# Two-layer hybrid attention trunk: conditioning products moved between a group's scores and the transposition of the previous group's weights

## The edit

`maps` takes a flag. With it, a pair's products are placed behind the scores of the group and ahead of the transposes of the previous group's weights. Five of the six pairs of layer 0 and three of the four of layer 1 move into a `maps` call; in both layers the last pair stays where it was. No product is added or dropped, and `pair_turn` stays in place.

```diff
-    def maps():
+    def maps(fill=False):
...
         s.extend([("scores", m), ("softmax", m)])
+        if fill:
+            pair()
         s.extend(("probs", v) for v in scored)
         s.append(("softmax", m + 1))
...
     first_half(6)
-    maps()
+    maps(True)
     s.append(("split_lo", 8))
-    pair()
     choice()
...
     first_half(7)
-    maps()
+    maps(True)
     s.append(("split_lo", 9))
-    pair()
     mix()
     choice()
     second_half(7)
     pair_turn()
     s.append(("split_hi", 10))
-    maps()
+    maps(l == 0)
     s.append(("split_lo", 10))
     mix()
     choice()
     first_half(8)
-    if l == 0:
-        pair()
     choice()
     second_half(8)
...
     s.append(("split_hi", 11))
-    maps()
+    maps(True)
     s.append(("split_lo", 11))
     mix()
     choice()
     choice()
     first_half(9)
-    pair()
     second_half(9)
     pair_turn()
     s.append(("split_hi", NI))
     maps()
     mix()
     first_half(10)
-    if l == 0:
-        pair()
-    maps()
+    maps(l == 0)
     s.append(("split_lo", NI))
```

## What the kernel has to compute

```python
for l in range(2):                                   # x is 256 x 1024, float32
    mod = silu(c) @ w_ada[l] + b_ada[l]              # conditioning: 6 x 1024 values
    sh1, sc1, g1, sh2, sc2, g2 = split(mod, 6)
    h = rms_norm(x, norm1_gain[l]) * (1 + sc1) + sh1
    proj = h @ w_in[l]                               # columns of four head groups
    o = concat(diff_attention, moba_attention, forgetting_attention, dsa_attention)
    x = x + g1 * (o @ w_out[l])
    h = rms_norm(x, norm2_gain[l]) * (1 + sc2) + sh2
    x = x + g2 * (conv_glu(h @ w_ffn_up[l]) @ w_ffn_down[l])
return rms_norm(x, final_gain)
```

## Where the time went without the edit

| | |
|---|---|
| median of three runs | 712.32 us (709.55 to 712.62) |
| profiled execution | 708.24 us, of which the span is 706.4 us |
| busy, TensorE matmul | 688.7 us (98%) |
| busy, VectorE | 514.8 us (73%) |
| busy, ScalarE | 407.0 us (58%) |
| share of the chain that ended last | TensorE 85%, VectorE 8%, ScalarE 3%, DMA 2% |

### Its profile

How to read it: one execution, slowest core, us unless ns; L and a number is a source line. 1 busy time by engine, 2 the same in 40 slices (tenths; PEclk the granted TensorE clock), 3 DMA queues, 4 the chain that set the end, 5 groups by cost and what they waited for, 6 DMA issues and landing times.

```text
span 706.4 us, 14484 instructions
## 1 busy us (share of the span) xinstructions
PE 688.7 (98%) x5960; PEld 631.0 (89%) x5960; DVE 514.8 (73%) x944; ACT 407.0 (58%) x674; POOL 122.4 (17%) x95
## 2 busy tenths in 40 slices
PE   8999999999999999999999999999999999999995
PEld 7797898899999999999999888879988888888893
DVE  0565897657888888787767579883689777877776
ACT  2377665734646565646455685673577566655652
POOL 2011013013054535363010010310400000000001
PEclk9999999999999999999999999999999999999998
DMA  8989995655585858587754765656527676555511
GB/s 350 377 249 295 420 383 214 223 196 180 169 308 180 296 182 298 181 296 264 290 177 153 265 252 199 220 199 240 179 74 241 152 259 230 179 179 184 187 47 59
DMA packets 76360, 159.37 MB, mean 226 GB/s; under 512 B 4071, under 2 KB 60168, under 8 KB 67592
## 3 DMA queue, kind: packets, MB, share of 16 engines
q1 hardware_dynamic: 76296, 158.46, 63.8%
HBM read 156.81 MB, written 1.64 MB: 224 GB/s over the span
## 4 chain that ended last, share of the span: by engine, by line
PE 85%; DVE 8%; ACT 3%; DMA 2%; issue 1%; POOL 0%; SPq 0%; POOLq 0%; DVEq 0%
PE bank L981 19%; PE bank L982 18%; PE bank L983 18%; PE bank L1353 11%; PE bank L1355 5%; PE bank L994 4%; DVE w_lo L1748 2%; DMA direct<-in_w_ada 2%; ACT work L1621 1%; PE bank L1027 1%; DVE score L1938 1%; PE bank L1294 1%; PE bank L1137 1%; DVE top L1937 1%; PE bank L1242 1%
## 5 line engine op out<-in xcount | busy, mean ns | idle before, releaser
L1748 DVE TENSOR_TENSOR w_lo<-raw,w_hi 128x2048 fp32r<-128x2048 f32 (+2 forms) x95 | 233.2, 2455 | 68.3 <-ACT w_hi L1467 68.0
L1467 ACT ACTIVATE w_hi<-raw 128x2048 fp32r<-128x2048 f32 (+2 forms) x95 | 179.1, 1887 | 99.7 <-PE bank L983 88.3
L981 PE MATMUL bank<-act_both,w_hi 128*128 128x256 f32 x720 | 206.2, 286 | 0.0
L982 PE MATMUL bank<-act_both,w_hi 128*128 128x256 f32 x720 | 203.7, 283 | 0.0
L983 PE MATMUL bank<-act_both,w_lo 128*128 128x256 f32 x720 | 203.6, 283 | 0.0
L981 PEld LDWEIGHTS bank<-act_both,w_hi 128*128 128x128 f32 x720 | 138.0, 192 | 2.7 <-issue 2.3
L982 PEld LDWEIGHTS bank<-act_both,w_hi 128*128 128x128 f32 x720 | 138.1, 192 | 0.1
L983 PEld LDWEIGHTS bank<-act_both,w_lo 128*128 128x128 f32 x720 | 138.0, 192 | 0.0
L1353 PE MATMUL bank<-act_both,w_hi 128*128 128x512 f32 x320 | 114.0, 400 | 0.0
L1355 PE MATMUL bank<-act_both,w_lo 128*128 128x256 f32 x320 | 89.9, 281 | 0.0
L1353 PEld LDWEIGHTS bank<-act_both,w_hi 128*128 128x128 f32 x320 | 60.1, 188 | 14.8 <-issue 0.2
(11 more groups left out here) (206 smaller groups left out, 1118.1 us busy)
## 6 DMA issues: line engine op xcount, KB each, us to landing
direct<-in_w_ada SPq DMA_DIRECT2D x48, 1024.0 KB, 9.0
raw<-in_w_ffn_up SPq DMA_DIRECT2D x44, 1024.0 KB, 5.1
raw<-in_w_ffn_down SPq DMA_DIRECT2D x22, 1024.0 KB, 4.9
raw<-in_w_in SPq DMA_DIRECT2D x19, 1024.0 KB, 5.3
raw<-in_w_out SPq DMA_DIRECT2D x8, 1024.0 KB, 5.4
raw<-in_w_in SPq DMA_DIRECT2D x2, 984.0 KB, 11.5
bias<-toeplitz SPq DMA_DIRECT2D x4, 384.0 KB, 11.8
xT<-in_x SPq DMA_DIRECT2D x1, 1024.0 KB, 4.9
```

Of the source, the lines that this page charges most:

```text
L981: pe.matmul(dst, lh, rh, start=first, stop=False, skip_group_check=check)
L982: pe.matmul(dst, lh, rl, start=False, stop=False, skip_group_check=check)
L1467: nc.scalar.activation(w_hi[n % RAW][:, 0:cols], raw[n % RAW][:, 0:cols], ACT.Copy).then_inc(hi_done, 1)
L1748: nc.vector.tensor_tensor(w_lo[n % RAW][:, s], raw[n % RAW][:, s], w_hi[n % RAW][:, s].bitcast(F32), ALU.subtract).then_inc(lo_done, 1)
```

## A guess before measuring

TensorE was taken to have work almost without a break where the change acts. Minus 1.4 us, plus 0.5, plus or minus a microsecond in VectorE's queue gave about 0.8 us gained: 711.5 us, range 707.5 to 715.0.

## Measured

Slower: a run takes 0.97% more time than it did.

The changed kernel took 717.08 us in the median of 15 runs, the kernel before 711.05 us beside it. The ratio is 1.0097, with a 95% interval of 1.0080 to 1.0114. That is about 6.9 us slower by the ratio, and 6.0 us by the two medians. The profiled execution of the changed kernel took 719.21 us, with a span of 717.4 us.

What follows compares the result with a forecast made beforehand.

Steps and rivals of the forecast that it cites:

- The step that failed: Layer 1, VectorE's copy of the weights: transposes 1.9 us later may make it wait, but most should be absorbed.
- The queue: VectorE's queue, about 55 us long in layer 1, met by TensorE again only at 472.93: plus or minus a microsecond.
- The moves themselves sum to zero on TensorE: No work added or removed: a pair of 64 small matmuls takes 1.88 us on TensorE wherever it stands.
- A stall was said to come back at a later meeting: A stall hidden by the pair would only come back later at L1335, where both such meetings cost 1.6 us.
- The strongest way to the slower side: VectorE idles 1.88 us at each of layer 1's three moved pairs, passing on 5.6 us: about 718 us; slower chance 0.15.
- The gain of up to 1.4 us: TensorE's waits at the weights' transposition (L1294), 1.1 us for ScalarE and 0.3 us for VectorE, all a filler can hide.
- The wait for the first pair's weights: Layer 0's first pair, called 0.52 us earlier, waits up to about 0.6 us for its load, taking back about 0.5 us.

## Review

### Why the prediction was wrong

711.5 us were forecast, with 707.5 to 715.0 as the range, and 717.08 us were measured. The main cause: in each layer the first moved pair holds the transposes back by its own length, about 2 us. VectorE idles behind them, 1.91 us in layer 0 and 1.83 us in layer 1. At the next transposition TensorE then waits 1.6 us for VectorE's mix, the combination of two maps that it is to transpose, and runs at a lower clock behind the wait. Each layer loses about 3.2 us in this way. With only this pair put back, the kernel took 711.06 us against 709.65 us before (ratio 1.0019); with only this pair moved, 715.18 us (1.0084). With all pairs moved and VectorE's idle time filled by work that it had to do anyway, it took 711.24 us against 709.91 us (1.0029).

- *The step that failed.* The prediction said that transposes 1.9 us later "may make VectorE wait before it copies the weights, but it runs behind TensorE there, so most of that should be absorbed". In the first moved pair's group VectorE does not run behind: it takes the scores within a fraction of a microsecond of their end, and nothing is absorbed. The queue, for which the sum had plus or minus a microsecond, cost 3.17 us in layer 0 and 3.15 us in layer 1. Nor was it the copy that waited. It was the second softmax, which writes into the one of three buffers that the held-back transposes read. The timeline of the kernel before would have shown it, with the two softmax steps 0.66 us apart there. At the later moved pairs of layer 0 the picture held better: VectorE idled 1.16, 1.73 and 1.26 us there, twice before a copy, and TensorE waited for no mix behind them.
- *The pair took time away from between two meetings.* From the start of the transposition to the end of the mix VectorE took 6.3 us in layer 0 both times. With the pair behind the transposes, TensorE came to the next transposition 7.2 us after the first (73.98 to 81.22 us) and found the mix done; with the pair ahead it comes after 4.8 us (79.69 to 84.51 us). "The moves themselves sum to zero on TensorE" held for the work and not for the waits.
- *A stall was said to come back at a later meeting, since the queue's length is unchanged.* That was right as a mechanism, and it works against the change: with VectorE's mix of two maps taken ahead of its unrelated step of choosing (1.7 us), the wait moved from the mix to the copied weights, 1.4 us in each layer, and the kernel took 718.17 us, no less than the changed kernel.
- *The clock had no term in the sum.* Behind the two waits of 1.6 us the changed kernel's granted clock was at 0.54 to 0.61 in stretches of 2 us, which cost 1.56 us more in layer 0 and about as much in layer 1. With the waits filled by idle products the clock stayed at 1.00 there, and 1.56 us came back in each layer; that kernel took 715.28 us against 709.65 us before.
- *The strongest way to the slower side* was put at 5.6 us, for three idlings of 1.88 us in layer 1. The size was near the 6.9 us measured, the place wrong: it is one pair in each of the layers, at about 3.2 us each, of which half is the clock.
- *The gain of up to 1.4 us* at the transposes came only in small part: the waits for ScalarE there are 1.1 us in four places, before and after, and only the one wait of 0.3 us for VectorE, in layer 1, is hidden. The terms as written sum to a gain of 0.9 us, where 0.8 us was stated; nothing hangs on it.
- *The wait for the first pair's weights* was put at about 0.5 us, with a gap of 0.10 us between the halves of the pair read as a wait for a load. The chain of waits of the kernel before has that gap as "issue", time in which TensorE waited for nothing that the profile shows, so that no run shows the load behind it. After the change the gap is 0.12 us, and the pair takes 2.2 us as before. The whole group began 3.5 us later in that trace, so what an earlier call would meet isn't settled.
- *Bank 7.* That a pair called earlier would wait for VectorE to turn the pair before it out of PSUM bank 7, which the pairs share, was not foreseen. TensorE waits 2.0 us for that in layer 0, 1.49 us of it at one place, where the trace loses 1.31 us. The wait is still there with the first pair put back, as is a new one of 0.9 us for ScalarE in layer 1. Both stand in the remaining 0.2 to 0.3%, and no run took either away alone.

The trace after is 11.0 us longer than the one before, more than the 6.0 us between the medians. 3.5 us of it lie ahead of every moved instruction: TensorE waits 2.1 us there for ScalarE, whose split waits for a weight load. All five traces with the first pair moved ahead have such a wait, 1.3 to 2.1 us, and the three others have none. The same work stands before it in all of them, and why their loads land later was not found out. So it isn't shown whether the change causes this wait; with VectorE's idle time filled the kernel was 0.29% slower than before, so that it can hardly be worth more than that. In that run it was 1.6 us in a profiled execution of 712.44 us; other executions of that kernel took down to 709.42 us.

### What to carry to other kernels

Filler work on an engine that never idles is not free to place: it delays what stands behind it, and it takes its length out of the time that another engine had between two meetings. Before moving it, look up on the other engine's timeline what waits for the delayed result (a reused buffer as much as the result itself), and how much slack the next meeting has: here VectorE needed 6.3 us from one meeting to the next, had 7.2 us and was left 4.8 us. If the filler must go there, give the other engine something to do in the gap as well.

### What the runs showed of the hardware

A short wait of TensorE can cost twice. Of six waits of 1.4 to 1.6 us at its next meetings with VectorE behind the first moved pair (two each in the changed kernel, with the first pair moved alone, and with VectorE's mix taken ahead of its choosing), four were followed by stretches of 2 us with a granted clock of 0.50 to 0.61, near the lower level of 1.2 GHz. Two were not, in the same instructions of the other layer. Of five waits of 1.5 to 1.8 us for bank 7, one in each run with the later pairs moved, one was followed by a granted clock of 0.50 and four by 1.00. Behind that one fall, a pair's 64 small products took 3.43 us in place of 1.88 us.
